# A dilated-attention encoder layer on one core: the weighing of a step put directly behind one turning and one scoring, twice per round

## The chip, the cores and the metric

The kernel runs on one core of a Trainium2 chip. The metric is the device time of one execution in microseconds (us), lower is better. Three runs of the kernel before gave 3896.5, 3899.77 and 3902.12 us, median 3899.77 us.

## What is computed

One encoder layer is applied to two sequences (4096 and 2048 tokens, width 1024) that share their weights. Twelve heads of 64 channels are each attended to under three dilated windows, and the three outputs are merged by their softmax denominators. A Fourier branch runs beside the attention, both are gated, and an output projection with a residual ends the layer. Cut to what matters here, for one pattern:

```python
s = jnp.einsum('brnqhd,brnkhd->brnhqk', qb, kb, preferred_element_type=jnp.float32) * scale + bias
s = jnp.where(mask[:, None], s, NEG)
lse = jax.nn.logsumexp(s, axis=-1)
p = jnp.exp(s - lse[..., None])
o = jnp.einsum('brnhqk,brnkhd->brnqhd', p.astype(vb.dtype), vb, preferred_element_type=jnp.float32)
```

## The kernel before

The program runs in stages, one behind the other: setup, two halves of the input projection (the second also carries the Fourier branch, in small pieces between projection products, lines 555, 572 and 576), the attention, and the combination with the output projection. The change is in the attention, on TensorE alone.

The attention goes through six pairs of heads. For each pair it takes 72 steps. A step is two units, and a unit is 128 queries of one pattern and residue class against the 256 keys (192 at an end, 192 or 128 for dilation 16) around them, for both heads of the pair. The 72 steps of a pair fall into nine stretches of eight: dilation 1, 4 and 16 of the short sequence (b), then two stretches of each dilation of the long one (a).

A step passes through all engines:

- `score` (line 1181, matmuls on line 1196), TensorE: query times key for two units and two heads, in three products of split halves, 12 matmuls per step. Each contracts 64 rows and has 128 columns of weights (64*128 in the profile); the two heads lie in the two halves of the rows and run beside each other. It waits until step q-2 has been read from its PSUM bank (`biased`) and until the queries are packed (`packed`).
- `add_bias` (line 1304, work on line 1316), VectorE: four additions of the bias with a running minimum.
- `exponent` (line 1253, line 1258), ScalarE: four exponentials.
- `turn_p` (line 1201, transposes on line 1211), TensorE: 16 transposes of 64 rows and 128 columns (64*128), to two PSUM banks, `ps_low` and `ps_high`. It waits for the exponentials of its step and until the copies of the step before have emptied the banks.
- `copy_low` (line 1262) on ScalarE and `copy_high` (line 1320) on VectorE bring the turned tiles back to SBUF.
- `weigh` (line 1215, matmuls on line 1229), TensorE: P times V, 32 matmuls per step in the trace, each of 128 rows and 64 columns (128*64), the two halves of the queries in the two halves of the columns. It waits for the copies of its own step and for its output bank, and at each eighth step for the values. It has half as many matmuls in the one stretch where a unit has a single block of keys (dilation 16 of b), as has `turn_p`.
- `copy_o`, VectorE for even steps (line 1332) and ScalarE for odd ones (line 1274), empties the output bank.

GpSimd packs queries for dilation 1 and 4 (`pack`, line 1145) and clears unused rows of values once the weighing of every eighth step is done (`clear`, line 1138). SyncE issues the stores of outputs and the loads of values, keys and queries once per round, when both `copy_o` of that round are done (line 1094).

The order of work on each engine is written out by hand, in rounds of two steps, 36 rounds per pair and 216 in all. In the text below T is a turning, S a scoring, W a weighing. TensorE's round j (line 1234) is T(2j+1), S(2j+3), S(2j+4), T(2j+2), W(2j), W(2j+1). ScalarE's round (line 1281) is copy_o(2j-1), copy_low(2j+1), exponentials of 2j+3, copy_low(2j+2), exponentials of 2j+4; VectorE's (line 1339) has copy_o(2j-2), copy_high(2j+1), bias of 2j+3, copy_high(2j+2), bias of 2j+4.

Of the kernel before, what the change touches and what calls it, by code (L numbers as in the profile page):

```python
# [1010 lines left out]
def attention(core):  # L1011
# [15 lines left out]
    with ExitStack() as st:  # L1027
# [20 lines left out]
        def pairs(engine, body):  # L1048
            for it in range(PAIRS):
                body(it, it < PAIRS - 1)  # L1050

        def wait(engine, semaphore, count):
            if not isinstance(count, int) or count > 0:
                engine.wait_ge(semaphore, count)

        def here(it, more, q):

            return (q >= 0 or not (isinstance(it, int) and it == 0)) and (q < PER or more)
# [120 lines left out]
        @block.tensor  # L1179
        def _(pe):  # L1180
            def score(it, q):

                if q % PER == 0:
                    pe.wait_ge(b_in, pair_of(it, q) * (16 * B_PIECES) + 16 * B_PIECES)
                if q % PER == 24:
                    pe.wait_ge(a_in, pair_of(it, q) * (16 * A_PIECES) + 16 * A_PIECES)
                wait(pe, biased, it * (4 * PER) + 4 * (q - 1))
                if place(q) in loose:
                    pe.wait_ge(packed, it * packs(PER) + packs(q) + 1)
                for i, u in enumerate(two(q)):  # L1190
                    have = region[parts[place(q)].name]
                    query = u.queries(have[:, 0:2, :]) if u.dil == LANES else q_packed[q % RING][:, i]
                    for n, (x, y) in enumerate(((0, 2), (0, 3), (1, 2))):
                        for e in range(2):
                            rows = slice(HD * e, HD * (e + 1))
                            ins = pe.matmul(ps_s[q % 2][e][:, 2 * P * i:2 * P * i + u.w],  # L1196
                                            query[rows, x, :], u.keys(have[rows, y, :]),
                                            start=(n == 0), stop=(n == 2))
                ins.then_inc(scored, 1)

            def turn_p(it, q):

                pe.wait_ge(exp_done, it * PER + (q + 1))
                wait(pe, low_copied, it * PER + q)
                wait(pe, high_copied, it * PER + q)
                for i, u in enumerate(two(q)):
                    for e in range(2):
                        for j, (at, _, _) in enumerate(u.chunks):
                            for to, lo in ((ps_low, 0), (ps_high, HD)):
                                rows = slice(lo, lo + HD)  # L1210
                                ins = pe.transpose(to[:, ((2 * i + e) * 2 + j) * HD:((2 * i + e) * 2 + j + 1) * HD],  # L1211
                                                   p[q % RING][rows, i, e, at:at + P], core.ident[rows, rows])
                ins.then_inc(p_turned, 1)

            def weigh(it, q):

                n = place(q)
                if q % 8 == 0:
                    wait(pe, v_cleared[n % BUFS], it * each(n_clears, n) + same(n_clears, n) + n_clears[n])
                    pe.wait_ge(v_in[n % BUFS], it * (16 * each(n_loads, n)) + 16 * (same(n_loads, n) + n_loads[n]))  # L1220
                pe.wait_ge(low_copied, it * PER + (q + 1))
                pe.wait_ge(high_copied, it * PER + (q + 1))
                wait(pe, o_copied[q % 2], it * (PER // 2) + q // 2)
                for i, u in enumerate(two(q)):
                    for e in range(2):
                        to = i * PW + e * VW
                        for j, (_, chunk, _) in enumerate(u.chunks):
                            for have, lo in ((p_low, 0), (p_high, HD)):
                                ins = pe.matmul(ps_o[q % 2][lo:lo + HD, to:to + VW], have[q % RING][:, i, e, j, :],  # L1229
                                                v[n % BUFS][:, chunk, e * VW:(e + 1) * VW],  # L1230
                                                start=(j == 0), stop=(j == len(u.chunks) - 1))
                ins.then_inc(pv_done, 1)

            def body(it, more):
                for j in range(PER // 2):
                    turn_p(it, 2 * j + 1)
                    for h in range(2):
                        if here(it, more, 2 * j + 3 + h):
                            score(it, 2 * j + 3 + h)
                    if here(it, more, 2 * j + 2):  # L1240
                        turn_p(it, 2 * j + 2)
                    for h in range(2):
                        weigh(it, 2 * j + h)

            for q in range(3):
                score(0, q)
            pe.wait_ge(cleared, RING)
            turn_p(0, 0)
            pairs(pe, body)

        @block.scalar
# [361 lines left out]
```

## Time and profile before

| what | value |
|---|---|
| median of three runs | 3899.77 us |
| the profiled execution's own time | 3901.64 us |
| span of the profiled execution, first to last instruction | 3899.9 us |
| mean granted TensorE clock, share of full speed | 0.983 |
| TensorE (PE) busy | 3731.8 us (96%) |
| VectorE (DVE) busy | 2516.6 us (65%) |
| ScalarE (ACT) busy | 1702.4 us (44%) |
| attention stage | from about 2236 to 3285 us of the span |

Busy times are sums over instructions of one engine. Starts of TensorE instructions are recorded, their ends are modelled, so that matmuls overlap in the rows and a busy TensorE is not a TensorE at its peak: whether it can go faster is read from the distance between starts. PEld is TensorE's loading of weights.

### The profile page before, as it was taken

Reading aid. Unit: us, or ns where it says so; the run is one execution under the profiler, and the core shown is the slowest. Engines: PE = TensorE matmul, PEld = TensorE weight load, DVE = VectorE, ACT = ScalarE, POOL = GpSimd, SP = SyncE. Lnnn points to the kernel's source line nnn. Section 1 sums busy time; section 2 is a strip of 40 time slices with the busy share of each in tenths; the row PEclk is TensorE's granted clock in tenths of the full one; section 3 lists DMA queues with packets and bytes.
Section 4 is the critical chain, followed back from the end, with each engine's and each line's share of the span. In section 5 each row is a group of like instructions: output and inputs, shape, how many; then the busy total and the mean of one; then the engine's idle time right before and its main releaser. Section 6 shows DMA issues by size and latency. Waiting matters only on the chain. (4 is left out here: it accounts for less than half of the span.)

```text
span 3899.9 us, 99819 instructions
## 1 busy us (share of the span) xinstructions
PE 3731.8 (96%) x38254; PEld 3210.4 (82%) x38254; DVE 2516.6 (65%) x7654; ACT 1702.4 (44%) x4499; POOL 400.3 (10%) x674
## 2 busy tenths in 40 slices
PE   6999999999979999999999689999999997999999
PEld 5888888888867777778888579999899997788887
DVE  5666666666646344434444378888898887777775
ACT  3333333333322111111111179898898997333332
POOL 0000000000000000000000133424233341000000
PEclk9999999999999999999999899999999998999999
DMA  4445555544447875777554587787867775666665
GB/s 139 164 158 155 160 166 152 152 162 164 148 147 222 240 213 167 194 196 204 144 147 143 155 235 199 190 214 174 213 172 205 193 194 159 229 240 240 240 241 181
DMA packets 607705, 722.43 MB, mean 185 GB/s; under 512 B 38299, under 2 KB 474651, under 8 KB 604732
## 3 DMA queue, kind: packets, MB, share of 16 engines
q1 hardware_dynamic: 607356, 717.55, 62.1%
q8 instruction: 246, 4.03, 0.4%
q14 instruction: 103, 0.84, 0.1%
HBM read 383.67 MB, written 337.94 MB: 185 GB/s over the span
## 5 line engine op out<-in xcount | busy, mean ns | idle before, releaser
L555 PE MATMUL p_ps<-p_w_hi,p_h_hi 128*128 128x512 f32 (+1 forms) x3072 | 1151.7, 375 | 22.5 <-DVE p_w_lo L873 21.0
L555 PE MATMUL p_ps<-p_w_lo,p_h_hi 128*128 128x512 f32 (+1 forms) x3072 | 1123.5, 366 | 0.0
L555 PE MATMUL p_ps<-p_w_hi,p_h_lo 128*128 128x512 f32 (+1 forms) x3072 | 1122.2, 365 | 0.0
L1258 ACT ACTIVATE att_p<-att_p,att_o 128x256 f32<-128x256 f32 (+2 forms) x1728 | 684.2, 467 | 117.4 <-DVE att_o L1316 116.5
L555 PEld LDWEIGHTS p_ps<-p_w_hi,p_h_hi 128*128 128x128 f32 x3072 | 581.7, 189 | 129.3 <-issue 31.3
L555 PEld LDWEIGHTS p_ps<-p_w_hi,p_h_lo 128*128 128x128 f32 x3072 | 581.3, 189 | 98.5
L555 PEld LDWEIGHTS p_ps<-p_w_lo,p_h_hi 128*128 128x128 f32 x3072 | 582.3, 190 | 92.6 <-issue 1.9
L1316 DVE CUSTOM_DVE_ANT_0 att_p<-att_ps_s,att_bias 128x256 f32<-128x256 f32 (+2 forms) x1728 | 560.4, 381 | 56.4 <-PE att_ps_s L1196 51.1
L1229 PE MATMUL att_ps_o<-att_v,att_p_low 128*64 128x65 f32 x6528 | 437.3, 225 | 9.9 <-issue 9.5
L1229 PE MATMUL att_ps_o<-att_v,att_p_high 128*64 128x65 f32 x6528 | 437.6, 225 | 7.8 <-issue 7.8
L1229 PEld LDWEIGHTS att_ps_o<-att_v,att_p_low 128*64 128x64 f32 x6528 | 403.2, 139 | 26.2 <-issue 11.0
L1229 PEld LDWEIGHTS att_ps_o<-att_v,att_p_high 128*64 128x64 f32 x6528 | 403.4, 139 | 10.4 <-issue 10.4
L826 DVE TENSOR_SCALAR p_denom<-p_expo 128x256 f32<-128x256 f32 x144 | 50.4, 350 | 552.9 <-ACT p_expo L703 552.9
L828 DVE RECIPROCAL p_denom<-p_denom 128x256 f32<-128x256 f32 x144 | 329.2, 2286 | 4.9
L1327 DVE COPY att_p_high<-att_ps_high 128x512 f32<-128x512 f32 x384 | 264.9, 690 | 87.5 <-PE att_ps_high L1211 85.3
L1460 PE MATMUL out_ps_y<-out_w_hi,out_m_hi 128*128 128x512 f32 x768 | 308.4, 401 | 1.5 <-DVE out_m_lo L1560 1.4
L1460 PE MATMUL out_ps_y<-out_w_lo,out_m_hi 128*128 128x512 f32 x768 | 304.1, 396 | 0.0
L1460 PE MATMUL out_ps_y<-out_w_hi,out_m_lo 128*128 128x512 f32 x768 | 304.0, 396 | 0.0
L1211 PE MATMUL att_ps_low<-ident,att_p 64*128 64x64 f32 x3264 | 286.5, 227 | 5.3 <-issue 3.1
L794 DVE TENSOR_REDUCE p_sumsq<-p_squares 128x8 f32<-128x512 f32 x144 | 98.8, 686 | 294.7 <-ACT p_squares L658 294.7
L1211 PE MATMUL att_ps_high<-ident,att_p 64*128 64x64 f32 x3264 | 288.1, 228 | 0.3 <-issue 0.3
L658 ACT ACTIVATE p_squares<-p_ps 128x512 f32<-128x512 f32 x144 | 86.2, 599 | 456.0 <-PE p_ps L555 456.0
(108 smaller groups left out, 5159.1 us busy)
## 6 DMA issues: line engine op xcount, KB each, us to landing
scratch_qk<-p_staging SPq DMA_DIRECT2D x72, 1024.0 KB, 5.6
out_o<-scratch_o SPq DMA_DIRECT2D x144, 396.0 KB, 5.4
att_qk_a<-scratch_qk SPq DMA_DIRECT2D x192, 256.0 KB, 4.5
scratch_o<-att_o SPq DMA_DIRECT2D x168, 264.0 KB, 3.4
p_x<-x SPq DMA_DIRECT2D x48, 512.0 KB, 7.0
scratch_h_t<-p_h_hi SPq DMA_DIRECT2D x48, 512.0 KB, 7.5
scratch_h_t<-p_h_lo SPq DMA_DIRECT2D x48, 512.0 KB, 6.5
p_h_hi<-scratch_h_t SPq DMA_DIRECT2D x48, 512.0 KB, 4.4
```

The lines of the kernel that those rows point to most:

```text
L555: ins = pe.matmul(ps[c][:, 0:width[c]], a[s][:, k, :], b[:, k, cols], start=(k == 0 and n == 0), stop=(k == KC - 1 and n == 2))
L658: act.activation(squares[:], ps[c][:], ACT.Square).then_inc(sq_done, 1)
L794: dve.tensor_reduce(sumsq[:], squares[:].rearrange("p (h w) -> p h w", w=HD), AX.X, ALU.add).then_inc(chain, 1)
L826: dve.tensor_scalar(denom[:, w], expo[:, w], 1.0, None, ALU.add).then_inc(chain, 1)
L828: dve.reciprocal(denom[:, w], denom[:, w]).then_inc(chain, 1)
L1211: ins = pe.transpose(to[:, ((2 * i + e) * 2 + j) * HD:((2 * i + e) * 2 + j + 1) * HD], p[q % RING][rows, i, e, at:at + P], core.ident[rows ...
L1229: ins = pe.matmul(ps_o[q % 2][lo:lo + HD, to:to + VW], have[q % RING][:, i, e, j, :], v[n % BUFS][:, chunk, e * VW:(e + 1) * VW], start=(j ...
L1258: ins = act.activation(at, at, ACT.Exp, bias=o[n % BUFS][:, (2 * q + i) % STRETCH, PW + e:PW + e + 1], scale=-1.0)
L1316: dve.tensor_tensor_reduce(p[q % RING][:, i, e, 0:u.w], ps_s[q % 2][e][:, 2 * P * i:2 * P * i + u.w], bias[:, u.d, e, u.lo:u.lo + u.w], -1 ...
L1327: ins = dve.tensor_copy(p_high[q % RING][:], have)
L1460: ins = pe.matmul(ps_y[2 * s + c][:], a[s][:, k, :], b[:, k, c * BANK:(c + 1) * BANK], start=(k == 0 and n == 0), stop=(k == KC - 1 and n ...
```

## The change

TensorE's round becomes T(2j+1), S(2j+3), W(2j), T(2j+2), S(2j+4), W(2j+1): a turning, a scoring and a weighing, twice. No instruction is added or removed, no other engine's program changes, and the waits inside `turn_p`, `score` and `weigh` stay as they are. The turning of step 2j+1 now also has the guard that the one of step 2j+2 had; for it the guard is always true.

```diff
             def body(it, more):
                 for j in range(PER // 2):
-                    turn_p(it, 2 * j + 1)
                     for h in range(2):
+                        if here(it, more, 2 * j + 1 + h):
+                            turn_p(it, 2 * j + 1 + h)
                         if here(it, more, 2 * j + 3 + h):
                             score(it, 2 * j + 3 + h)
-                    if here(it, more, 2 * j + 2):
-                        turn_p(it, 2 * j + 2)
-                    for h in range(2):
                         weigh(it, 2 * j + h)
```

## Rows read from the trace of the kernel before

**Rows 1.** The page, busy time by engine: TensorE over the whole span.

```profile
PE 3731.8 (96%) x38254; PEld 3210.4 (82%) x38254; DVE 2516.6 (65%) x7654; ACT 1702.4 (44%) x4499; POOL 400.3 (10%) x674
```

**Rows 2.** Stretches: start:end, length, busy per engine, granted clock, DMA share, GB/s.

```profile
2236.00:3285.00 1049.00, 1001.52 (x24768) 963.28 (x24768) 892.04 (x4104) 926.34 (x2376) 381.34 (x655) 0.98 0.75 194
...
2733.40:2737.90 4.50, 4.50 (x122) 4.36 (x124) 3.97 (x20) 4.09 (x12) 0.35 (x2) 1.00 0.54 147
```

**Rows 3.** Timeline of TensorE, one round, dilation 16: start us, duration us.

```profile
2742.19 0.22 PE L1229 MATMUL att_ps_o<-att_v,att_p_high 128*64 128x65 f32 x1
2742.34 0.27 PE L1211 MATMUL att_ps_low<-ident,att_p 64*128 64x64 f32 x1
...
2742.45 0.22 PE L1211 MATMUL att_ps_low<-ident,att_p 64*128 64x64 f32 x1
...
2742.82 0.22 PE L1211 MATMUL att_ps_low<-ident,att_p 64*128 64x64 f32 x1
...
2742.86 1.57 PE L1196 MATMUL att_ps_s<-att_qk_a 64*128 64x192 f32 x24
2744.27 0.21 PE L1211 MATMUL att_ps_low<-ident,att_p 64*128 64x64 f32 x1
...
2744.69 0.22 PE L1211 MATMUL att_ps_low<-ident,att_p 64*128 64x64 f32 x1
...
2744.85 0.27 PE L1229 MATMUL att_ps_o<-att_v,att_p_low 128*64 128x65 f32 x1
...
2744.96 0.22 PE L1229 MATMUL att_ps_o<-att_v,att_p_low 128*64 128x65 f32 x1
...
2746.71 0.22 PE L1229 MATMUL att_ps_o<-att_v,att_p_low 128*64 128x65 f32 x1
...
2746.86 0.27 PE L1211 MATMUL att_ps_low<-ident,att_p 64*128 64x64 f32 x1
```

**Rows 4.** Timeline of TensorE, second projection: Fourier pieces of two shapes between products.

```profile
1220.79 0.40 PE L555 MATMUL p_ps<-p_w_hi,p_h_lo 128*128 128x512 f32 x1
1221.02 3.60 PE L572 MATMUL p_ps_dft<-p_dft_in,p_dft_first_a 128*128 128x512 f32 x8
...
1224.69 0.39 PE L555 MATMUL p_ps<-p_w_lo,p_h_hi 128*128 128x512 f32 x1
...
1402.44 0.39 PE L555 MATMUL p_ps<-p_w_hi,p_h_lo 128*128 128x512 f32 x1
1402.76 3.64 PE L572 MATMUL p_ps_dft<-p_dft_in,p_dft_first_b 64*64 64x512 f32 x8
...
1406.67 0.40 PE L555 MATMUL p_ps<-p_w_lo,p_h_hi 128*128 128x512 f32 x1
```

**Rows 5.** Timelines of ScalarE and VectorE, one round of dilation 1, 256 keys.

```profile
2667.15 0.38 ACT L1278 ACTIVATE att_o<-att_ps_o 128x260 f32<-128x260 f32 x1
...
2668.34 1.72 ACT L1258 ACTIVATE att_p<-att_p,att_o 128x256 f32<-128x256 f32 x4 [0.31 <-DVE att_o L1316]
2669.97 0.57 ACT L1269 ACTIVATE att_p_low<-att_ps_low 128x512 f32<-128x512 f32 x1
...
2672.05 0.38 ACT L1278 ACTIVATE att_o<-att_ps_o 128x260 f32<-128x260 f32 x1
...
2666.33 0.42 DVE L1336 COPY att_o<-att_ps_o 128x260 f32<-128x260 f32 x1
2666.97 0.69 DVE L1327 COPY att_p_high<-att_ps_high 128x512 f32<-128x512 f32 x1 [0.21 <-PE att_ps_high L1211]
...
2671.23 0.43 DVE L1336 COPY att_o<-att_ps_o 128x260 f32<-128x260 f32 x1
```

**Rows 6.** Waits of TensorE in the attention: us in total, times, longest us.

```profile
PE att_ps_s L1196 <- POOL att_q L1153: 21.6, 6, 8.1
PE att_ps_o L1229 <- issue: 9.8, 19, 1.0
```

**Rows 7.** Timeline of GpSimd, third pair: packing of step 24 and behind.

```profile
2647.04 5.75 POOL L1153 CAST att_q<-att_qk_a 128x256 fp32r<-128x256 f32 x10 [8.26 <-DMA att_qk_a<-scratch_qk]
```

## The prediction

> **What bounds the kernel now.** I read the page first: TensorE is busy for 96% of the span [rows 1], no other engine for more than 65%. The busy time per stretch comes next, since the change touches the attention alone: 1049 us in which TensorE is busy for 1001.5, ScalarE for 926 and VectorE for 892 [rows 2]. Three engines stand close together, so busy shares don't say which one ends last. The timeline of TensorE does, by the distance of its starts. In the round from 2742.34 to 2746.86 us [rows 3], 4.52 us long, no start is late for want of data: T takes 0.52 to the first S, two S take 1.41, T takes 0.58, two W take 2.01, and inside W the starts of pairs follow each 0.058 us (30 distances in 2744.96 to 2746.71). At the same time ScalarE has 4.09 us and VectorE 3.97 us of work in 4.50 us [rows 2]. In dilation 1, the widest steps, a round takes 4.90 us from copy_o to copy_o on both engines (2667.15 to 2672.05; 2666.33 to 2671.23), with at least 0.31 and 0.21 us idle [rows 5]. So TensorE's own row of instructions sets the end; waits add to it only at a few places [rows 6]. Whatever lengthens that row lengthens the kernel.
>
> **What the change does to that row.** It keeps every instruction and moves W(2j) in front of T(2j+2) and S(2j+4). What changes is the number of places where one kind follows another. T and S have the shape 64*128, W has 128*64. Before, a round goes from T to W once and from W to T once: two switches of shape. After, it goes S to W, W to T, S to W, W to T: four.
>
> Price of W to T: the first T starts 0.15 us behind the last W (2742.19 to 2742.34), where the pitch is 0.06, and the second pair of T follows 0.11 us later, where the six behind it take 0.37, or 0.06 each [rows 3]. That is 0.09 + 0.05 = 0.14 us lost. T to W: 0.16 for 0.06, then 0.11 for 0.06 (2744.69, 2744.85, 2744.96), so 0.15 [rows 3]. S to T, no switch, loses nothing that shows: the 24 S start within 1.57 - 0.27 = 1.30 us, taking T's modelled 0.27 us for their unseen last duration, and T starts 0.11 us later, about their own pitch [rows 3].
>
> S to W does not occur before. The nearest rows are in the Fourier pieces, where a wide matmul is followed by another shape [rows 4]. Eight pieces of 128*128 between products of the same shape take 3.90 us from the product before to the second one behind (1220.79 to 1224.69); eight of 64*64 with the same 512 elements take 4.23 (1402.44 to 1406.67). The two switches cost 0.33 us, 0.165 each, with long streams on both sides. A long stream in front thus doesn't hide the switch. I take 0.145 for S to W, between T to W, which is nearest, and this; the ends are 0.09 (only the late first start) and 0.165.
>
> T to S happens twice per round instead of once. Its first S starts 0.03 us behind the last T [rows 3], earlier than T's pitch, but the first S of a block may be slower than the others, which the row of 24 doesn't show. Bound: 0 to one pitch of 0.06; I take 0.03.
>
> Two more switches and one more entry: 2 x 0.145 + 0.03 = 0.32 us per round, x 216 rounds = **69 us**. The rounds with half as many W have as many switches.
>
> The Trainium skill has a rule that speaks against this order: "TensorEngine Tiling (Array Packing)", Key Properties, says that going over to another tiling mode, not just another tile, drains TensorE. The trace agrees in kind (0.15 us where the pitch is 0.06 [rows 3]). The skill's "TensorE: Matmul & The Clock Gate" gives some 128 cycles for the drain in its phases of a matmul; at the full clock that the stretch has (1.00 [rows 2], 2.4 GHz) an estimate from it is 0.053 us, so 432 more switches would be 23 us where the rows make 63.
>
> **What gives some of it back.** First, six times TensorE waits for packed queries, 21.6 us in all [rows 6]. GpSimd idles 8.26 us there for the load of the long sequence's queries and keys [rows 7]; SyncE issues the last of these loads behind copy_o of round 7, and S(24), in round 10, needs them. Work between round 7's end and S(24) is covered by that wait: 2.4 rounds of 0.32 us, and, newly in front of S(24), T(22) and W(20) of half size, 0.2 + 0.15 + 0.47 = 0.8 us. That is 1.6 us per pair, below the mean of the five shorter waits ((21.6 - 8.1) / 5 = 2.7), so **-9.5 us** for six pairs. Second, W stands idle 9.8 us in 19 places for nothing that the profile shows ("issue") [rows 6]. A slower pace may shorten these; between 0 and 9.8 I take **-5 us**.
>
> **What costs nothing, and its cover.** W(2j) itself waits for no new thing: its copies are those that T(2j+1) already needed. T(2j+2) needs the copies of step 2j+1. They had two S as cover, 1.41 us; now one S, one W and two boundaries, 0.70 + 0.93 + 0.3 = 1.9 us; the copies themselves take 0.57 to 0.69 [rows 5]. The cover of the other half falls from two W, 2.01, to the same 1.9. From the end of S(2j+3) to T(2j+3) lay S, T, two W, 0.70 + 0.58 + 2.01 = 3.3 us for bias and exponentials; now W, T, S, W, some 3.6. S(2j+4), which had 4.5, is the one brought down to that. The output bank of W(2j) must be empty earlier in the round, but VectorE's copy_o(2j-2) follows a W that also ends earlier. If these covers failed, T would stand and S and W behind it. SyncE's wait and GpSimd's clearing both hang on odd steps, whose W stays last in the round; so the loads and stores go out once per round, in the same order. GpSimd's packing runs at least three steps behind a score that it waits for.
>
> **Sum.** 69 - 9.5 - 5 = +54.5 us on the profiled execution's 3901.6 us; the median of the runs is 1.9 us below it. 3899.8 + 54.5 = 3954 us.
>
> **The rivals.**
>
> (a) S to W costs nothing, since the scores stream longer than a turning. For it: no row shows that very pair. Against it: rows 4. Then T to W (0.15) goes once and W to T (0.14) comes once; with the entry 0.03 x 216 = 6 us, less 14.5: about 3892, within 0.2%. Chance 0.06 with the case below in it.
>
> (b) Faster: W placed behind each S gives TensorE work where S and W now wait. Place: the six waits for packing and the 19 of W. Price: at most 21.6 + 9.8 = 31 us, so 3868 if the switches are free. It decides only if a switch costs under 31 / 432 = 0.07 us, less than half of what rows 3 show. Chance 0.04.
>
> (c) A new wait: the steadier order brings T(2j+2) to ScalarE's copy_low before that is through. ScalarE has 4.59 us of work in 4.90 [rows 5]; that its order is copy_o, copy, exponentials leaves one half of the round 0.38 us fuller. If T waited that once a round, 82 us came on top: 4036. Against it: the round becomes 5.2 us and every shortest cover grows. Chance 0.06.
>
> That the change doesn't do what it says would need TensorE to reorder its matmuls across a round; the rows show them in program order. 0.01, counted with (a), whose time it gives.
>
> **How the numbers follow.** The forecast, a slower kernel by switches, has 0.84. Its bounds: switches at 0.09 and no entry, 0.18 x 216 = 39, less 9.5 and 9.8, +20 us; switches at 0.165 and an entry of 0.06, 0.39 x 216 = 84 and nothing given back. The range of 3924 to 3980 leaves out only the outermost end of the forecast, and the rivals. A measurement of this kernel tells 0.2%, 8 us, from no change. Slower by more: 0.84 + 0.06 = 0.90. Of (a) with its 0.06, 0.05 go to the same and 0.01 to faster, with the 0.04 of (b): same 0.05, faster 0.05.
>
> **What would show it.** In the changed kernel's timeline a W starts some 0.2 us behind the last S, and its second pair 0.1 later; a round of dilation 16 of a takes 4.84 us instead of 4.52; TensorE's waits for packing fall to about 12 us; ScalarE's and VectorE's busy times stay. Wrong it is if S to W shows the plain pitch, if T starts late behind a copy, or if the rounds keep their 4.5 us.

## The result, and the profile after

The changed kernel takes 3944.41 us (median of four runs, 3942.29 to 3945.73) where the one before takes 3898.14 beside it: ratio 1.0119, 95% interval 1.0101 to 1.0136. It is **46 us slower**; forecast were 54.5 on the median of before, 3954 us in a range of 3924 to 3980. On another chip both were timed again: 3945.57 to 3904.7 us, ratio 1.0109 (1.0094 to 1.0125), 41 us.

The page and the stretch of the attention, in the form of [rows 1, 2]:

```profile
span 3944.0 us, 99819 instructions
...
PE 3801.6 (96%) x38254; PEld 3227.8 (82%) x38254; DVE 2540.7 (64%) x7654; ACT 1718.6 (44%) x4499; POOL 405.2 (10%) x674
```

```profile
2236.00:3330.00 1094.00, 1071.74 (x24768) 980.86 (x24768) 915.16 (x4104) 944.04 (x2376) 386.31 (x656) 0.98 0.70 186
```

The span grew by 3944.0 - 3899.9 = 44.1 us, the attention by about 45, so all of it lies there; the window's edges are read to the microsecond. The same 24768 matmuls now keep TensorE busy for 70 us longer (1071.7 for 1001.5), while the time in which it is not busy fell from 47 to 22 us. A higher busy time without one more instruction is a first sign that TensorE is paying for something between its instructions, since its rows overlap.

The timeline of TensorE for one round of the same stretch of the third pair as in [rows 3] (start us, duration us):

```profile
2753.67 0.22 PE L1229 MATMUL att_ps_o<-att_v,att_p_low 128*64 128x65 f32 x1
...
2753.83 0.27 PE L1211 MATMUL att_ps_low<-ident,att_p 64*128 64x64 f32 x1
...
2753.94 0.22 PE L1211 MATMUL att_ps_low<-ident,att_p 64*128 64x64 f32 x1
...
2754.35 0.89 PE L1196 MATMUL att_ps_s<-att_qk_a 64*128 64x192 f32 x12
2755.17 0.27 PE L1229 MATMUL att_ps_o<-att_v,att_p_low 128*64 128x65 f32 x1
...
2755.28 0.22 PE L1229 MATMUL att_ps_o<-att_v,att_p_low 128*64 128x65 f32 x1
...
2756.09 0.22 PE L1229 MATMUL att_ps_o<-att_v,att_p_low 128*64 128x65 f32 x1
...
2756.25 0.27 PE L1211 MATMUL att_ps_low<-ident,att_p 64*128 64x64 f32 x1
...
2756.77 0.89 PE L1196 MATMUL att_ps_s<-att_qk_a 64*128 64x192 f32 x12
2757.60 0.27 PE L1229 MATMUL att_ps_o<-att_v,att_p_low 128*64 128x65 f32 x1
...
2758.68 0.27 PE L1211 MATMUL att_ps_low<-ident,att_p 64*128 64x64 f32 x1
```

The round takes 4.85 us, 2753.83 to 2758.68, for 4.52. Here is the pair that the trace of before did not have: the last S starts at 2754.35 + 0.89 - 0.27 = 2754.97, the first W at 2755.17, 0.20 us later where the scores follow each other at 0.11 (0.62 us over the block). The second pair of W comes 0.11 us behind the first, where the others keep 0.058. That is 0.09 + 0.05 = 0.14 us, as at W to T (2753.67, 2753.83, 2753.94). Over the 429 places of this trace where a W directly follows an S the median is 0.205 us.

Why the second pair is late too shows in the weight loads at this S to W:

```profile
2755.17 0.13 PEld L1229 LDWEIGHTS att_ps_o<-att_v,att_p_low 128*64 128x64 f32 x1
...
2755.22 0.14 PEld L1229 LDWEIGHTS att_ps_o<-att_v,att_p_low 128*64 128x64 f32 x1
```

The first load starts 0.20 us behind the last S and together with its own product (2755.17). The second again starts 0.06 us ahead of its product (2755.28), as loads do inside a block, so that product is late too. No load of the new shape is drawn ahead of the switch here.

The waits of TensorE in the attention, in the form of [rows 6] and like them from 2300 us on; "issue" is what the profile calls idle time for which it shows nothing that the engine waits for:

```profile
PE att_ps_s L1196 <- POOL att_q L1153: 7.4, 5, 2.2
PE att_ps_o L1229 <- issue: 2.7, 4, 1.1
PE att_ps_high L1211 <- issue: 1.1, 2, 0.9
PE att_ps_low L1211 <- issue: 1.1, 3, 0.5
PE att_ps_s L1196 <- issue: 0.5, 2, 0.3
```

The wait for packing fell from 21.6 to 7.4 us, the idle places of the weighing from 9.8 to 2.7. No T waits for a copy or an exponential there; one did at the very start of the attention, for 2.4 us, as one did before the change for 1.9.

### The profile page after: what moved, and what is told of

The parts are those of the page before. It is cut to its first block and busy times, and to the rows that moved or that the text cites. A ratio compares the mean times of both kernels' runs of the same rounds, so it can differ in the third digit from the quotient of the medians.

```text
span 3944.0 us, 99819 instructions
## 1 busy us (share of the span) xinstructions
PE 3801.6 (96%) x38254; PEld 3227.8 (82%) x38254; DVE 2540.7 (64%) x7654; ACT 1718.6 (44%) x4499; POOL 405.2 (10%) x674
## 5 line engine op out<-in xcount | busy, mean ns | idle before, releaser
L1229 PE MATMUL att_ps_o<-att_v,att_p_high 128*64 128x65 f32 x6528 | 480.2, 226 | 4.3 <-issue 4.2
L1229 PE MATMUL att_ps_o<-att_v,att_p_low 128*64 128x65 f32 x6528 | 479.7, 226 | 2.3 <-issue 2.1
L1229 PEld LDWEIGHTS att_ps_o<-att_v,att_p_low 128*64 128x64 f32 x6528 | 418.4, 139 | 60.4 <-issue 26.3
L1229 PEld LDWEIGHTS att_ps_o<-att_v,att_p_high 128*64 128x64 f32 x6528 | 418.6, 139 | 3.7 <-issue 3.7
L1211 PE MATMUL att_ps_low<-ident,att_p 64*128 64x64 f32 x3264 | 298.3, 231 | 3.8 <-ACT att_p_low L1267 2.4
L1211 PE MATMUL att_ps_high<-ident,att_p 64*128 64x64 f32 x3264 | 298.4, 231 | 1.1 <-issue 1.1
```

## The experiments

Six of them are edits of the kernel before, three of the changed kernel (the transpose in it, T S T S W W, and T W S twice), and one is the changed kernel again. All are compared with the kernel before in runs on the same chip. The listings are cut to the lines that change; `it`, `j`, `q` are as in the program. Waits and idle places are read from 2300 us on, from one trace of each kernel.

**Two switches by hand.** In the order of before, one small transpose is put in front of the matmuls of every odd weighing:

```diff
                 wait(pe, o_copied[q % 2], it * (PER // 2) + q // 2)
+                if q % 2 == 1:
+                    pe.transpose(ps_o[1][:, 448:512], core.ident[0:HD, :], core.ident[0:HD, 0:HD])
```

> The order of before, with one extra transpose of the identity (64*128, 64 columns) in front of the matmuls of every odd weighing, into unused columns of its bank; the outputs stay. It adds two switches of shape per round (W to T shape, T shape to W) and nothing else. Theory (a switch of shape costs 0.145 us wherever it stands): 0.06 + 2 x 0.145 = 0.35 us per round, 76 us in 216 rounds, less some 25 us that the slower pace gives back, as it did in the changed kernel: +45 to +55 us. Rival (the changed kernel is slower by its order, through covers that became too short, and switches are free): 0.06 x 216 = 13 us at most.

Measured: 3971.98 us for 3910.85, ratio 1.0158 (1.0144 to 1.0172), +61 us. The timeline of that kernel between its two weighings, and two starts of the scorings of successive rounds of dilation 16 of a:

```profile
2760.95 0.22 PE L1231 MATMUL att_ps_o<-att_v,att_p_low 128*64 128x65 f32 x1
...
2761.11 0.28 PE L1225 MATMUL att_ps_o<-ident 64*128 64x64 f32 x1
2761.31 0.27 PE L1231 MATMUL att_ps_o<-att_v,att_p_low 128*64 128x65 f32 x1
...
2761.42 0.22 PE L1231 MATMUL att_ps_o<-att_v,att_p_low 128*64 128x65 f32 x1
...
2778.37 1.57 PE L1196 MATMUL att_ps_s<-att_qk_a 64*128 64x192 f32 x24
...
2783.25 1.57 PE L1196 MATMUL att_ps_s<-att_qk_a 64*128 64x192 f32 x24
```

From the last matmul of one W to the first of the next pass 0.36 us where 0.06 passed, and 0.11 to the one behind. The round is 4.88 us: 0.36 longer, for 0.35 computed. Of 216 x 0.36 = 78 us, 17 came back and not 25, so the time lies 6 us above the expected range. The same transpose elsewhere follows below; the rival without a price for switches, 13 us at most, is out.

**The same shape instead.** The same place, with a small matmul in the weighing's shape:

```diff
+                if q % 2 == 1:
+                    pe.matmul(ps_o[1][0:HD, 448:512], core.ident[:, 0:HD], core.ident[:, 0:HD], start=True, stop=True)
```

> As the run with the extra transpose, but the extra instruction is a matmul of 64 columns in the shape of the weighing (128*64, two passes), so no switch is added. Both theories: two passes at 0.03 to 0.06 us, 13 to 25 us in 216 rounds, less what the slower pace gives back: +5 to +20 us. The distance between this run and the one with the transpose is the price of 432 switches: 40 to 63 us by the switch theory, about 0 by the rival.

Measured: 3961.21 us, ratio 1.0129 (1.0113 to 1.0144), +50 us, so the distance in time is 11 us and not 40 to 63. That was a miss. Two rounds and the idle places of this run:

```profile
2778.02 1.57 PE L1196 MATMUL att_ps_s<-att_qk_a 64*128 64x192 f32 x24
...
2782.66 1.57 PE L1196 MATMUL att_ps_s<-att_qk_a 64*128 64x192 f32 x24
```

```profile
PE att_ps_o L1231 <- issue: 18.9, 23, 1.7
...
PE att_ps_s L1196 <- issue: 7.1, 8, 1.4
PE att_ps_low L1211 <- issue: 5.1, 12, 0.8
PE att_ps_high L1211 <- issue: 3.7, 6, 1.9
```

The round is 4.64 us, 0.12 longer by the two passes of the extra matmul: 26 us in 216 rounds. TensorE's idle places of the "issue" kind grew by 20 us, from 14.5 to 34.8. So the difference of the two times can't price the switch; their rounds can: the one with the transpose is longer by 4.88 - 4.64 = 0.24 us though it has one pass of 0.06 us less, so two switches make 0.30.

**The transpose where no switch is.** The first experiment's transpose, in front of the matmuls of every odd scoring:

```diff
+                if q % 2 == 1:
+                    pe.transpose(ps_s[1][0][:, 0:HD], core.ident[0:HD, :], core.ident[0:HD, 0:HD])
```

> The order of before with the very transpose (64*128, 64 columns) of the first experiment, but in front of the matmuls of every odd scoring, between T and S, which have its shape: as many instructions as there, no switch. Switch theory: 0.06 x 216 = 13 us, so some 50 us less than the run with the transpose in the weighing, and undisturbed rounds of dilation 16 of a only 0.05 to 0.06 us longer than 4.53. Rival (an extra instruction costs so much wherever it stands, since TensorE runs short of instructions): about the same +60 us as there.

Measured: 3936.32 us for 3904.7, ratio 1.0087 (1.0069 to 1.0104), +32 us. Two rounds and the idle places of this run:

```profile
2777.53 0.33 PE L1198 MATMUL att_ps_s<-att_qk_a 64*128 64x192 f32 x1
...
2782.11 0.33 PE L1198 MATMUL att_ps_s<-att_qk_a 64*128 64x192 f32 x1
```

```profile
PE att_ps_o L1231 <- issue: 12.2, 17, 1.8
...
PE att_ps_low L1213 <- issue: 11.6, 16, 1.6
PE att_ps_s L1198 <- issue: 11.1, 14, 1.8
PE att_ps_high L1213 <- issue: 8.4, 12, 1.9
```

The round is 4.58 us, 0.06 more: the step computed. Most of the rest is again idle time of that kind, 45.2 us in all (with a row of 1.9 that is not shown) in this profiled execution, which was the slowest of its five runs (3950.03 us). So the rival is right that an extra instruction costs more than its own time; it doesn't explain the longer rounds beside a switch. In undisturbed rounds the same instruction costs 0.06 us beside its own shape and 0.36 between two of the other: 0.30 for two switches.

**The changed kernel, again and with the transpose.** The changed kernel once more, and with the first experiment's edit in it.

> The changed kernel once more, beside the kernels that follow and on their chip: some 46 us above the kernel before.

> The order of the changed kernel with the same transpose in front of the matmuls of every odd weighing, two switches more: six per round. Switch theory: 0.35 x 216 = 76 us above the changed kernel, +120 us in all, and, as the idle places of the weighing and the wait for packing are already short there, nothing given back. Rival (the pace gives back): 25 us less, +97.

Measured: 3945.57 us and, with the transpose, 3959.6, both beside 3904.7: +14 us for the transpose. The expectation of 76 put it at the wrong place. In the changed order an odd W stands behind S, and S has the transpose's shape, so nothing was added but an instruction:

```profile
2964.07 0.90 PE L1196 MATMUL att_ps_s<-att_qk_a 64*128 64x192 f32 x12
2964.80 0.22 PE L1225 MATMUL att_ps_o<-ident 64*128 64x64 f32 x1
2964.95 0.27 PE L1231 MATMUL att_ps_o<-att_v,att_p_low 128*64 128x65 f32 x1
```

S to transpose is 0.11 us (the median of the run; by these rows the last S is at 2964.07 + 0.90 - 0.27 = 2964.70), transpose to W 0.15, together 0.06 more than S to W. It is the control that the run with the small matmul should have been: 216 x 0.06 = 13 computed, 14 measured, against 61 with two switches around the same instruction. Idle places of the "issue" kind stayed at 4.6 us here.

**Slower without a switch.** Three wider matmuls of the weighing's shape at the first experiment's place:

```diff
+                if q % 2 == 1:
+                    for _ in range(3):
+                        pe.matmul(ps_o[1][0:HD, 384:512], core.ident[:, 0:HD], core.ident[:], start=True, stop=True)
```

> The order of before, with three extra matmuls of the weighing's shape (128*64, 128 columns, two passes each) per round: six passes of 0.054 to 0.11 us, 0.32 to 0.65 us per round, no switch. It slows the pace without changing the order. If the pace alone shortens the waits for packing and the idle places of the weighing, the time grows by some 25 us less than 216 times the longer round of the undisturbed stretches; if it was the new order that gave them back, by about all of it, less 9 us at the six waits.

Measured: 4042.76 us for 3908.47, ratio 1.0335 (1.0321 to 1.0349), +134 us.

```profile
2812.52 1.57 PE L1196 MATMUL att_ps_s<-att_qk_a 64*128 64x192 f32 x24
...
2817.69 1.57 PE L1196 MATMUL att_ps_s<-att_qk_a 64*128 64x192 f32 x24
```

```profile
PE att_ps_s L1196 <- POOL att_q L1153: 13.9, 5, 4.4
PE att_ps_low L1211 <- issue: 11.1, 12, 2.1
PE att_ps_high L1211 <- issue: 7.1, 8, 1.8
PE att_ps_s L1196 <- issue: 5.7, 6, 1.3
```

The round is 5.17 us, 0.65 longer, 140 us in 216 rounds, of which 6 came back. The wait for packing shrank (21.6 to 13.9 us); the idle places did not, they grew (14.5 to 24.1 us). A slower pace alone thus doesn't explain the second of the two returns. For the first, the prediction's reckoning (2.4 longer rounds are covered per pair, 2.4 x 0.65 x 6 = 9 us) fits these 7.7 us, and the 3.3 of the next run (18.3 us, for 4 reckoned); it doesn't fit the transposes in the order of before (10.4 us in the weighing and 11.6 in the scoring, so 11 and 10 less for 5 and 1 reckoned).

**Only the even weighing moved.**

```diff
+                    for h in range(2):
+                        if here(it, more, 2 * j + 3 + h):
+                            score(it, 2 * j + 3 + h)
+                    weigh(it, 2 * j)
                     if here(it, more, 2 * j + 2):
                         turn_p(it, 2 * j + 2)
-                    for h in range(2):
-                        weigh(it, 2 * j + h)
+                    weigh(it, 2 * j + 1)
```

> T, two S, W, T, W: only the weighing of the even step is moved, in front of the second turning. Four switches as in the changed kernel (S to W, W to T, T to W, W to T), but both scorings in one run. Theory: 2 x 0.145 x 216 = 63 us, less 20 to 25 given back: +38 to +43 us. Rival (the split scorings make the time): about 0. If T behind the lone W waits for its copies (cover 1.2 us against copies of 0.6 to 0.7 us and the way there), more than 43 us, and the turning's first start is late.

Measured: 3955.04 us for 3908.47, ratio 1.0121 (1.0106 to 1.0137), +47 us, 4 above the expected range. Four switches with both scorings in one run cost what the changed kernel costs; the alternation of the scorings is not what makes the time. The round is 4.82 us:

```profile
2762.33 1.56 PE L1196 MATMUL att_ps_s<-att_qk_a 64*128 64x192 f32 x24
...
2767.15 1.56 PE L1196 MATMUL att_ps_s<-att_qk_a 64*128 64x192 f32 x24
```

That is 0.30 more than before, two switches of 0.15, and 0.03 less than the changed kernel's 4.85, which enters S from T twice.

**Only the scorings split: T, S, T, S, W, W.** In the changed kernel:

```diff
                             score(it, 2 * j + 3 + h)
+                    for h in range(2):
                         weigh(it, 2 * j + h)
```

> T, S, T, S, then both W in one run: the turnings and scorings alternate as in the changed kernel, the weighings don't. Two switches per round as before. Switch theory: only the second entry from T to S, 0.03 x 216 = 6 us, plus waits of the second turning for its copies, whose cover is one scoring (0.7 to 0.8 us) against some 0.95 us of copy and the way there: up to 0.3 x 216 = 65 us, which the timeline would show as a late turning behind a score. Rival (order alone, switches free): the same 44 us as the changed kernel without any late turning.

Measured: 3962.42 us for 3910.85, ratio 1.0139 (1.0121 to 1.0158), +52 us, by late turnings:

```profile
2969.69 0.89 PE L1196 MATMUL att_ps_s<-att_qk_a 64*128 64x192 f32 x12
2970.76 0.24 PE L1211 MATMUL att_ps_low<-ident,att_p 64*128 64x64 f32 x1 [0.18 <-DVE att_p_high L1326]
```

The last S starts at 2969.69 + 0.89 - 0.27 = 2970.31 and T only 0.45 us later, for 0.11, held by VectorE's copy. One scoring is too short a cover for the copies. The changed kernel has a weighing beside it there, and no such wait.

**T, W, S, twice.** In the changed kernel:

```diff
+                        weigh(it, 2 * j + h)
                         if here(it, more, 2 * j + 3 + h):
                             score(it, 2 * j + 3 + h)
-                        weigh(it, 2 * j + h)
```

> T, W, S, twice per round: four switches like the changed kernel, but at other borders (T to W, W to S), and no T to S at all. Switch theory: 2 x 0.145 x 216 = 63 us, less 20 to 25: +38 to +43 us, so the count of switches makes the time and not which pair meets. Rival (the price is one of the pair S to W alone): two more W to S and one more T to W would then cost only the 0.15 us of the one T to W, 32 us gross, +10 to +20.

Measured: 4258.14 us for 3910.85, ratio 1.0887 (1.0872 to 1.0902), +347 us. The run says nothing of switches: something else decides. The timeline of VectorE and TensorE at one weighing, and the wait from 2300 us on:

```profile
2969.93 0.24 PE L1211 MATMUL att_ps_low<-ident,att_p 64*128 64x64 f32 x1 [0.23 <-issue]
...
2971.20 0.42 DVE L1334 COPY att_o<-att_ps_o 128x260 f32<-128x260 f32 x1
...
2971.77 0.24 PE L1229 MATMUL att_ps_o<-att_v,att_p_low 128*64 128x65 f32 x1 [1.12 <-DVE att_o L1334]
```

```profile
PE att_ps_o L1229 <- DVE att_o L1334: 177.8, 177, 1.5
```

W(2j) waits for its output bank. VectorE empties that bank with copy_o(2j-2), which stands in its program behind the bias of step 2j+2, and that scoring now ends only one turning earlier. The program of VectorE would have to move along. In the changed kernel a W, a T and an S lie between the two.

**Half a scoring between: T, S, half S, T, half S, W, W.** `score` takes a list of its units; the waits go with the first and the signal with the second.

```diff
+                    if here(it, more, 2 * j + 4):
+                        score(it, 2 * j + 4, (0,))
                     if here(it, more, 2 * j + 2):
                         turn_p(it, 2 * j + 2)
+                    if here(it, more, 2 * j + 4):
+                        score(it, 2 * j + 4, (1,))
```

> T, S, half S (its first unit), T, the other half, W, W: two switches as before, but the second turning now stands between the units of the second scoring, and a run of dense matmuls is only W, W, T. Theory (the changed kernel got back some 25 us because scorings lie between the dense runs, not by its pace): a second entry from T to S, 0.03 to 0.05 x 216 = 6 to 11 us, less up to 20 us of idle places: between -15 and +5 us. If the copies' cover of one and a half scorings (1.05 to 1.25 us) is too short, late turnings as in the run with alternating turnings and scorings, up to +50 us. Rival (it was the pace): +6 to +11 us.

Measured: 3929.87 us for 3904.7, ratio 1.0065 (1.005 to 1.0079), +25 us: outside the expected -15 to +5.

```profile
2764.94 1.23 PE L1199 MATMUL att_ps_s<-att_qk_a 64*128 64x192 f32 x18
...
2769.57 1.23 PE L1199 MATMUL att_ps_s<-att_qk_a 64*128 64x192 f32 x18
```

The round is 4.63 us, 0.11 more than 4.52 where 0.03 to 0.05 were expected, and 216 x 0.11 = 24 is as much as the loss; what the 0.11 is made of is not shown. The idle places did not shrink (24.1 us). So the theory that a scoring between the dense runs is enough to take them away fell as well. None of these orders beats the kernel before.

## Why the prediction was right

**Bound.** TensorE's own row was the bound, and each round got longer by what was added to it: from 2300 us on, no T, S or W of the changed kernel waits for another engine beyond the known wait for packing. Rival (c), a new wait at a copy, did not come: with a cover of one S and one W there is none, with one S alone there is (+52 us run).

**Price of a switch.** 0.145 us was taken for S to W, unseen before; the changed trace shows 0.14, and the transpose set between two weighings 0.15 on average (0.30 for two). That scores stream longer than turnings doesn't hide it, as the Fourier pieces [rows 4] had said; rival (a) is out.

**The round.** 4.84 us were forecast for dilation 16 of a, 4.85 measured; 216 x 0.33 = 71 us for the 69 of the sum. That takes all rounds for alike; the first stretch of dilation 1 of a bears it out, where the median round grew from 4.92 to 5.27 us.

**What comes back** is the term that was mis-sized: 14.5 us were taken, some 25 came (71 - 46). The waits show 23 of them. The wait for packing fell by 21.6 - 7.4 = 14.2 us where 9.5 were taken; a second execution of the changed kernel has 10.0 us there. The idle places fell by 9.1 us over all kinds (14.5 to 5.4; 7.2 in the second execution) where 5 were taken, and for another reason than "a slower pace": the run slowed without a switch had more of them. On the second chip 71 - 41 = 30 us came back, of which these waits make 19, against the one trace of before; the other 11 are not accounted for. So both returns were taken too small, the first by a mechanism that some of the runs bear out and the second by one that they contradict; that the sum came within 9 us is owed to the price of the switches.

Idle time in TensorE's "issue" rows from 2300 us on, by order of work, and how much of it stands at every 256th instruction (see below):

| order in a round | kernel | idle, us | at every 256th, us |
|---|---|---|---|
| T S S T W W | before; with the transpose in W; in S; with the small matmul; with three wide ones | 14.5; 16.3; 45.2; 34.8; 24.1 | 12.3; 16.3; 43.1; 31.9; 24.1 |
| T S s T s W W | second scoring halved | 24.1 | 16.5 |
| T S S W T W | even weighing moved | 9.3 | 9.0 |
| T S T S W W | scorings split (waits for copies beside) | 6.3 | 5.2 |
| T W S T W S | weighing before scoring (waits for the output bank beside) | 27.4 | 0.4 |
| T S W T S W | changed; again; with the transpose in W | 5.4; 7.2; 4.6 | 5.3; 6.6; 4.2 |

What TensorE waits for there can be read from the traces, though no row names it. Number all records on TensorE's two rows (products, weight loads, its own waits and branches) in the order of their starts. Without the run with W before S, the eleven traces have 311 idle places of this kind (the view lists those above 0.15 us), and 247 of them, 174 of 192 us, begin at a number that leaves 25 or 26 when divided by 256; places without a cause of this period would do so in one case of 128. Nearly all of the others, and of those of the run with W before S, are late starts of a T. The page has a DMA queue for instructions (packets, MB, share; the kernel before):

```profile
q8 instruction: 246, 4.03, 0.4%
```

Its packets have 16384 bytes each, and from 2300 us to the end of the attention before there are 188 of them for the 189 blocks of 256 instructions. At one idle place of the kernel before, the packet lands at 2762.30 us:

```profile
2763.80 0.21 PE L1211 MATMUL att_ps_low<-ident,att_p 64*128 64x64 f32 x1 [0.88 <-issue]
```

In 245 of the 247 places TensorE resumes 1.17 to 1.68 us behind such a landing; at block ends without an idle place the packet had landed 2.0 to 2.8 us ahead in the median of each trace. So these are places where TensorE has run out of instructions and waits for the next block of its program.

One trace each, so the small differences mean little; but every kernel with the order of before has 14 us or more, and every one with the changed order some 7 or less, also when an instruction is added. That the order goes with it is shown. Why a block comes late less often in the changed order stays open. Rival (b) lived on these returns and was right that they exist: some 25 us, against the 63 of the switches.

**The rule of drains.** The Trainium skill, "TensorEngine Tiling (Array Packing)", Key Properties, has TensorE drained at a change of tiling mode. The trace agrees at S to W (0.20 us where the pitch is 0.11). The prediction's estimate from the 128 cycles that the Trainium skill gives in "TensorE: Matmul & The Clock Gate", step by step through the phases of a matmul, 0.053 us, is little more than a third of the 0.14 that was measured. By the rows, the second pair behind the switch is late too.

## What to carry to other kernels

Where TensorE is the bound, count in its program how often the shape of the tile (rows x columns) changes per round, and price a change from the distance of starts, first and second pair, not from busy time. An interleaving that looks better balanced has to earn those switches by waits that it removes; here 432 switches cost 63 us and the waits to win were about 36. Move a stage on one engine only after reading where its producers and consumers stand in the other engines' programs: a weighing one stage earlier waited 178 us for a copy that stands in VectorE's program behind the bias of the scoring just ahead. And where an engine idles without a named cause, number its instructions and see whether the places recur at a fixed step.

## What was not expected of the hardware

One extra small instruction per round of TensorE, 0.06 us (the transpose) or 0.12 (the matmul, two passes) in the undisturbed round, cost 32 and 50 us in the order of before. Idle places make 31 and 20 us of the growth in the profiled executions, single ones up to 1.9 us long; the transpose in the changed order cost 14 us, with next to none. Nearly all of these places stand at every 256th instruction of TensorE, 1.17 to 1.68 us behind the landing of a packet of instructions: an engine whose products start every 0.06 us can be held up by the supply of its own program.
